# Sums of squares by token and inverses spread by a product in eleven norms of a two-block model on one Trainium2 core

## The chip, the cores and the metric

The kernel runs on one core of a Trainium2 chip. The metric is the device time of one execution in microseconds. Three runs of the kernel before gave 3436.9, 3438.56 and 3443.4 us, so its median is 3438.56 us.

## The reference, cut to what matters

512 tokens of 1024 features pass through two layers of token mixers and a gated FFN, then through a state-space block with a mixture of experts, and through a last norm. Everything is float32. The norms are what the change touches:

```python
def layer_norm(x, g, b):
    mu = jnp.mean(xf, axis=-1, keepdims=True)
    var = jnp.mean(jnp.square(xf - mu), axis=-1, keepdims=True)
    return (xf - mu) * lax.rsqrt(var + EPS) * g + b
def rmsnorm(h, w):
    return hf * lax.rsqrt(jnp.mean(hf * hf, axis=-1, keepdims=True) + RMS_EPS) * w
```

Layer norms stand at the input ("in"), behind the mixers of each layer ("ln1") and behind its FFN ("ln2"). The second block has root-mean-square norms ahead of its mixer ("x1"), ahead of the experts ("x2") and at the end ("final"). These six names stand for eight norms in an execution. In the mixers of each layer a 256-wide branch is layer-normed ("cfm"), and four branches of 256 features are rms-normed ("branch" 0 to 3).

## The kernel before, in words

An activation lies transposed: 128 partitions hold 128 features of each of 8 chunks, the free axis holds the 512 tokens (`sq[:, k, :]` is chunk k of the squares). The program of each engine is written out by hand; an engine takes its instructions in that order, and semaphore counts, found by building the program twice, join the engines.

A norm that stands alone goes like this. DVE takes off the mean (`centre`, L1896), ACT squares chunk after chunk (L1334), and PE sums over the features by a product of a 128x128 matrix of 1/1024 with the 128x512 squares, accumulated over the chunks (`norm`, `chunks`, `running`, `out2_var`; each product is issued in the helper `mm`, L605). So every partition of the PSUM bank holds the variance of all 512 tokens. ACT takes the root of it (128x512, `deviation`, L1326, behind a 1x1 probe that loads the table, L1323), DVE takes the reciprocal in place (128x512, `inverse`, L1887), and eight DVE operations multiply by gain and inverse (L1903, L1910). ACT adds the bias (L1342, L1521, L1584), and PE starts on the next products.

Each float32 product shows as two records of LDWEIGHTS and MATMUL. In "ln1" PE issues the products of one chunk of the modulation vector (`modulation`) right behind the sums of squares. In "x1" the squares come from ACT and DVE as "ln2" finishes. In "x2" four of the eight sums stand among the products of the mixer's output, and four behind them. In "final" PE adds up the experts' rows feature chunk by feature chunk, and the sums of squares follow two chunks behind.

In the mixers the squares of "cfm", branch 0 and branch 2 are ready early. Their sums stand on PE behind the last 64-column products of the gated linear attention (`variance`, L605), and ACT puts the three roots into `deviations`. When the attention matrix is whole ("amat"), DVE takes the reciprocal for "cfm" and scales it, ACT applies silu, DVE does branch 0, then the two halves of the gated branch ("gla", whose inverses need sums that PE makes behind the products "yb"), then branches 2, 3 and 1. PE meanwhile makes "yb", the two "gla" sums, and opens six banks of the mixing product; it takes branch 0 first, then 2, 3 and 1, as each is ready.

PSUM banks are taken in turn (`bank`), and a taker waits until the last holder's reader is done.

Of the kernel before, what the change touches and what calls it, by code (L numbers as in the profile page):

```python
# [136 lines left out]
def build(nc, io, marks, found):  # L137
    with ExitStack() as ctx:
# [152 lines left out]
        rs_tok = sb("rs_tok", [P, TB])  # L291
        probe = sb("probe", [P, 1])
        b_t = sq[:, 0:GROUPS, :]
        c_t = sq[:, GROUPS:2 * GROUPS, :]
# [20 lines left out]
        pooled = work[:, xw_at + 2 * T:xw_at + 6 * T].rearrange("p (r t) -> p r t", t=T)  # L315
        pool_raw = [a[:].rearrange("p a t -> p (a t)")[:, i * T:(i + 1) * T] for a in (padc, pads) for i in range(2)]

        def squares(width):
# [268 lines left out]
        def _(pe):  # L587
# [86 lines left out]
            def norm(tag, src, at, n, ones, center=True, width=T):  # L674
                if center and tag[0] == "in":
                    out = bank("mean", tag)
                    for k in range(n):
                        pe.wait_ge(s_x[k // 2], 16)
                        mm(out[:], ones, src[:, k, :], k == 0, k == n - 1, *(("mean", tag) if k == n - 1 else ()))
                if center and tag[0] == "cfm":  # L680
                    pe.wait_ge(dve_done, when("norm_in", tag))
                    chunks(("mean", tag), lambda k: ones, lambda k: src[:, k, :], n)
                chunks(("var", tag), lambda k: ones, lambda k: squares(width)[:, at + k, :], n, width=width,
                       ready=("square", tag))
                if ("var", tag) in MOD_AT_SPOT:
                    modulation(MOD_AT_SPOT["var", tag])

            def running(kind, tag, src, k, ready):
# [28 lines left out]
            for l in range(DEPTH):  # L717
# [89 lines left out]
                def variance(tag, rows_of):  # L807

                    chunks(("var", tag), lambda k: ones_mix, lambda k: rows_of[:, k, :], 2, ready=("square", tag))

# [144 lines left out]

            assert state["mod"] == MOD_CHUNKS
            for k in range(KD):
                running("var", ("x1",), sq, k, ("square", ("x1",)))

# [137 lines left out]

            def out2_var(m):

                pe.wait_ge(*reached("square", ("x2",), m))  # L1100
                mm(state["var"][:], ones_d, sq[:, m, :], m == 0, m == KD - 1, *((("var", ("x2",))) if m == KD - 1 else ()))

            def out2_products(half, outs, j, i):
# [16 lines left out]
            for half in range(2):  # L1120
                outs = [bank_in(4 * half + j, "out2", 4 * half + j) for j in range(4)]
                for i, k in enumerate(MIXED_ORDER):
                    if i % 8 == 0:
                        assert state["tile"] % 4 == 0
                        found[("out2_tiles", half, i // 8)] = ("tile", state["tile"])
                        for j in range(4):
                            loaded(base + 2 * (4 * half + j) + k // 8)
                    if i < MIXED - 2:
                        for j in range(4):
                            out2_products(half, outs, j, i)  # L1130
                    if i == 7:
                        used(4)
                    if half == 0 and 4 <= i + TURN_AHEAD < MIXED:
                        yt(i + TURN_AHEAD)
                    if half == 1 and i == 4:
                        state["var"] = bank_in(0, "var", ("x2",))
                    if half == 1 and i in (4, 6, 8, 10):
                        out2_var((i - 4) // 2)
                for j in range(4):
# [4 lines left out]
            for m in range(4, KD):  # L1144
                out2_var(m)
            state["job"] = 1
            w = tile().rearrange("p (k m) -> p k m", m=P)
            columns(("router",), w, lambda k: xT[:, k, :], EXPERTS, T, ("norm_out", ("x2",)))
# [145 lines left out]
            for m in range(KD):  # L1294
# [6 lines left out]
                for b in range(TB):  # L1301
                    mm(out[:, b * P:(b + 1) * P], h2[:, b, m * P:(m + 1) * P], ident, False, b == TB - 1,
                       *(("sums", m) if b == TB - 1 else ()))
                if m >= 2:
                    running("var", ("final",), sq, m - 2, ("square", ("final",)))
            for k in (KD - 2, KD - 1):
                running("var", ("final",), sq, k, ("square", ("final",)))


        @block.scalar  # L1310
        def _(act):
# [4 lines left out]
            def deviation(tag, eps="eps", width=T, scale=1.0, out=None):  # L1316

                if out is None:
                    if len(norms) >= 2:
                        act.wait_ge(dve_done, when("normed_all", norms[-2]))  # L1320
                    out = rstd[:, len(norms) % 2, 0:width]
                    norms.append(tag)
                nc.scalar.activation(probe[0:1, :], const("ones")[0:1, 0:1], ACT.Sqrt).then_inc(act_done, did.up())  # L1323
                act.wait_ge(pe_done, when("full", "var", tag))
# [31 lines left out]
            for l in range(DEPTH):  # L1356
# [85 lines left out]
                for j in range(TB):  # L1442
# [18 lines left out]
                    if j == TB - 1:  # L1461
                        for i, tag in enumerate((("cfm", l), ("branch", l, 0), ("branch", l, 2))):
                            deviation(tag, out=deviations[:, i, :])
                    for h in range(HEADS):
# [401 lines left out]
        def _(dve):  # L1866
# [14 lines left out]
            def inverse(tag, width=T, out=None):  # L1881

                if out is None:
                    out = rstd[:, len(norms) % 2, 0:width]
# [14 lines left out]
            def scaled(tag, dst, src, n, gcol, at=None):  # L1899

                inv = inverse(tag, out=at)
                for k in range(n):
                    nc.vector.scalar_tensor_tensor(out=dst[:, k, :], in0=src[:, k, :], scalar=gcol(k), in1=inv,  # L1903
                        op0=ALU.mult, op1=ALU.mult).then_inc(dve_done, did.up(("normed", tag, k), *([("normed_all",
                        tag)] if k == n - 1 else [])))

            def rms_scaled(tag, dst, src, gain, width=T):
                inv = inverse(tag, width)
                for k in range(KD):
                    nc.vector.scalar_tensor_tensor(out=dst[:, k, :], in0=src[:, k, :], scalar=gain(k), in1=inv,  # L1910
                        op0=ALU.mult, op1=ALU.mult).then_inc(dve_done, did.up(("normed", tag, k), *([("normed_all",
                        tag)] if k == KD - 1 else [])))

# [60 lines left out]
            for l in range(DEPTH):  # L1974
# [191 lines left out]
                nc.vector.memset(negmax[:, 0:1], 0.0).then_inc(dve_done, did.up(("amat", l)))  # L2166
                def branch(b, at=None):

                    dve.wait_ge(dve_done, did.n)
                    scaled(("branch", l, b), yn[:, 2 * b:2 * b + 2, :], y[:, 2 * b:2 * b + 2, :], 2,  # L2170
                           lambda k: col(l, "branch_g", 2 * b + k), at)

                scaled(("cfm", l), proj, proj, 2, lambda k: col(l, "cfm_g", k), deviations[:, 0, :])
# [755 lines left out]
```

## Time and profile before

| | |
|---|---|
| median of 3 runs | 3438.56 us |
| the profiled execution | 3444.45 us |
| its span in the trace | 3442.6 us |
| mean granted TensorE clock | 0.976 |
| busy: PE, DVE, ACT | 95%, 72%, 49% |

PE is TensorE's products, PEld its weight loads, DVE VectorE, ACT ScalarE. PEclk is the granted TensorE clock as a share of 2.4 GHz; 0.50 is the 1.2 GHz level. A line of the timeline gives start and length in us, engine, line, operation, tiles, shape, count, and in brackets the idle time before it with what ended it. Under a MATMUL, 128*128 is the weight tile and 128x512 the output.

### The profile page before, as it was taken

To read this page: it belongs to the slowest core of one execution; us is meant where nothing else is said; L and a number is where in the kernel's file an instruction comes from. 1 tells how busy PE (TensorE), PEld (TensorE's weight loads), DVE (VectorE), ACT (ScalarE), POOL (GpSimd) and SP (SyncE) were. 2 spreads that over 40 slices of the span, in tenths; PEclk is the share of its full clock that TensorE was granted. 3 is DMA by queue.
4 is the path that set the end of the run, shared out by engine and by line. 5 is a ranking of instruction groups with operands and counts; after the bars stand their busy time and mean duration, and the time that the engine had idled before them with its cause. 6 is when DMAs were issued, how large, how long until landed. Compare 5 with 4: busy or idle time off the path is not lost.

```text
span 3442.6 us, 43580 instructions
## 1 busy us (share of the span) xinstructions
PE 3278.4 (95%) x13510; PEld 2317.1 (67%) x13510; DVE 2461.8 (72%) x2995; ACT 1684.0 (49%) x2237; POOL 484.7 (14%) x625
## 2 busy tenths in 40 slices
PE   8989999999988999979999999799999999999997
PEld 3453677774453777756646657688878887878885
DVE  4874655454954746554548984799999999999996
ACT  3332433232341423232221133588888888878884
POOL 0000000000000000000000000233434433343340
PEclk9989999999989999999999999899999999999999
DMA  5111334331101443321110022699999999999995
GB/s 199 61 31 43 115 118 135 117 92 61 50 25 49 132 138 116 117 98 43 50 61 13 25 80 86 213 354 367 371 354 358 373 372 351 366 365 357 361 375 194
DMA packets 168015, 618.37 MB, mean 180 GB/s; under 512 B 18528, under 2 KB 18656, under 8 KB 167328
## 3 DMA queue, kind: packets, MB, share of 16 engines
q1 hardware_dynamic: 157232, 573.90, 46.3%
q0 software_dynamic: 10672, 43.00, 4.4%
q8 instruction: 69, 1.13, 0.1%
q14 instruction: 42, 0.34, 0.0%
HBM read 587.99 MB, written 28.84 MB: 179 GB/s over the span
## 4 chain that ended last, share of the span: by engine, by line
PE 79%; DVE 13%; issue 3%; ACT 2%; DMA 2%; POOL 0%; DVEq 0%; ACTq 0%; POOLq 0%; SPq 0%
PE bank L605 52%; PE bank L1241 24%; DVE w_part L2665 2%; DMA sb_ring<-in_w 2%; DVE sb_work L1925 1%; DVE sb_rstd L1887 1%; PE bank L1231 1%; PE bank L1192 1%; PE bank L1249 1%; DVE sb_work L2073 0%; DVE sb_work L2431 0%; DVE sb_work L2387 0%; DVE sb_work L2698 0%; ACT w_part L1790 0%; DVE sb_work L2693 0%
## 5 line engine op out<-in xcount | busy, mean ns | idle before, releaser
L2665 DVE TENSOR_TENSOR w_part<-sb_ring,w_part 128x1024 fp32r<-128x1024 f32 x762 | 889.8, 1225 | 65.0 <-ACT w_part L1790 64.3
L1790 ACT ACTIVATE w_part<-sb_ring 128x1024 fp32r<-128x1024 f32 x762 | 770.0, 1053 | 82.4 <-PE bank L1241 53.8
L1241 PE MATMUL bank<-w_part,xg_hi 128*128 128x512 f32 x2048 | 564.0, 397 | 0.0
L605 PE MATMUL bank<-h_hi,split_part 128*128 128x512 f32 x1408 | 444.4, 400 | 7.9 <-ACT h_hi L1521 7.9
L1241 PEld LDWEIGHTS bank<-w_part,xg_hi 128*128 128x128 f32 x2048 | 383.0, 188 | 89.1
L1241 PE MATMUL bank<-w_part,xg_lo 128*128 128x512 f32 x1024 | 321.0, 395 | 0.0
L605 PEld LDWEIGHTS bank<-h_hi,split_part 128*128 128x128 f32 x1408 | 265.7, 190 | 80.4 <-issue 15.6
L1241 PE MATMUL bank<-w_part,act_hi 128*128 128x512 f32 x1024 | 284.9, 400 | 2.0 <-DVE act_lo L2708 0.9
L605 PE MATMUL bank<-sb_hT,sb_ring 128*128 128x512 f32 x576 | 261.6, 612 | 11.7 <-ACT sb_hT L1342 11.7
L605 PE MATMUL bank<-h_lo,split_part 128*128 128x512 f32 x704 | 272.3, 394 | 0.0
L605 PE MATMUL bank<-act_hi_ff,split_part 128*128 128x512 f32 x704 | 229.1, 407 | 5.7 <-DVE act_lo_ff L2246 5.7
L1514 ACT ACTIVATE split_part<-sb_ring 128x1024 fp32r<-128x1024 f32 x136 | 142.6, 1051 | 178.0 <-PE bank L605 178.0
L1241 PEld LDWEIGHTS bank<-w_part,xg_lo 128*128 128x128 f32 x1024 | 192.6, 188 | 46.5
L605 PEld LDWEIGHTS bank<-sb_hT,sb_ring 128*128 128x128 f32 x576 | 112.8, 197 | 157.4 <-issue 155.3
L1241 PEld LDWEIGHTS bank<-w_part,act_hi 128*128 128x128 f32 x1024 | 187.4, 188 | 45.0 <-issue 3.9
L605 PE MATMUL bank<-sb_work 128*128 128x64 f32 (+7 forms) x1192 | 190.8, 351 | 27.9 <-DVE sb_work L2122 16.6
L605 PE MATMUL bank<-sb_work,sb_ring 128*128 128x512 f32 (+3 forms) x592 | 203.8, 499 | 10.6 <-DVE sb_work L1903 10.6
L1571 ACT ACTIVATE sb_work<-bank 128x512 f32<-128x512 f32 x88 | 52.8, 600 | 310.2 <-PE bank L605 296.6
L605 PE MATMUL bank<-sb_xT,sb_ring 128*128 128x512 f32 (+2 forms) x416 | 181.8, 621 | 11.7 <-ACT sb_xT L1342 11.7
L605 PEld LDWEIGHTS bank<-sb_work 128*128 128x128 f32 (+3 forms) x1192 | 136.2, 193 | 68.0 <-DVE sb_work L2122 19.1
L2204 DVE TENSOR_TENSOR split_part<-sb_ring,split_part 128x1024 fp32r<-128x1024 f32 x136 | 165.9, 1221 | 19.7 <-ACT split_part L1514 19.6
L605 PEld LDWEIGHTS bank<-sb_work,sb_ring 128*128 128x128 f32 (+2 forms) x592 | 111.7, 192 | 94.8 <-issue 75.1
(364 smaller groups left out, 4728.5 us busy)
## 6 DMA issues: line engine op xcount, KB each, us to landing
sb_ring<-in_w SPq DMA_DIRECT2D x768, 512.0 KB, 7.9
sb_ring<-in_wstream SPq DMA_DIRECT2D x304, 512.0 KB, 3.6
y_rows<-sb_padc POOLq DMA_DIRECT2D x1, 4096.0 KB, 17.7
sb_xT<-in_x SPq DMA_DIRECT2D x4, 512.0 KB, 7.2
x_rows<-sb_padc SPq DMA_DIRECT2D x1, 2048.0 KB, 9.8
residual<-sb_hT POOLq DMA_DIRECT2D x1, 2048.0 KB, 6.5
sb_hT<-residual POOLq DMA_DIRECT2D x1, 2048.0 KB, 8.1
x_rows<-sb_work SPq DMA_DIRECT2D x1, 2048.0 KB, 6.6
```

What stands on the lines that cost most here:

```text
L605: ins = nc.tensor.matmul(out, l, r, start=start, stop=stop)
L1192: ins = nc.tensor.transpose(out[:, k * P:(k + 1) * P], block_rows[:, (half * 4 + k) * P:(half * 4 + k + 1) * P], ident)
L1231: ins = nc.tensor.matmul(out[n][:], sel, biases[:, at + n * 512:at + (n + 1) * 512], start=True, stop=False)
L1241: ins = nc.tensor.matmul(out[n][:], l[:, k, :], r[:, n * 512:(n + 1) * 512], start=False, stop=(k, p) == (KD - 1, 2))
L1249: ins = nc.tensor.transpose(banks[6 + half][:, k * P:(k + 1) * P], u_part[:, half, k * P:(k + 1) * P], ident)
L1514: nc.scalar.activation(split_hi[t % NSPLIT], ring[:, n % RING, :], ACT.Copy).then_inc(act_done, did.up(("w_hi", l, t)))
L1571: nc.scalar.activation(ubuf[:, i % 4, 1:T + 1], bank_of("up", l, c, v)[:], ACT.Copy).then_inc(act_done, did.up(("free", "up", l, c, v), (" ...
L1790: nc.scalar.activation(w_hi[t % SPLITS], ring[:, t % RING, :], ACT.Copy).then_inc(s_hi, 1)
L1887: nc.vector.reciprocal(out, out).then_inc(dve_done, did.up())
L1925: nc.vector.scalar_tensor_tensor(out=dst[c], in0=a, scalar=b, in1=dst[c], op0=ALU.mult, op1=ALU.add).then_inc(dve_done, did.up())
L2204: nc.vector.tensor_tensor(split_lo[t % NSPLIT], ring[:, n % RING, :], split_hi[t % NSPLIT].bitcast(F32), ALU.subtract).then_inc(dve_done, ...
L2665: nc.vector.tensor_tensor(w_lo[t % SPLITS], ring[:, t % RING, :], w_hi[t % SPLITS].bitcast(F32), ALU.subtract).then_inc(s_lo, 1)
```

## The change

`BY_TOKEN` norms sum their squares by token: the squares are the stationary operand, 128 tokens at a time, and two columns of the 1/1024 matrix stream past. A chunk takes four such products where it took one wide one, and the variance of a token stands in its own partition, in a 128x8 block. ACT's root and DVE's reciprocal work on 128x8. DVE multiplies the identity by it into a 128x512 diagonal, and PE multiplies a matrix of ones by that, which puts the inverse of all tokens into every partition of a PSUM bank. The scaling reads it from there. The same is done in the mixers for "cfm" and branches 0 and 2 (`EARLY`), where the three products stand behind "yb", and branch 2 is scaled ahead of "gla" on DVE.

```diff
+            def token_var(tag, k):
+                pe.wait_ge(*reached("square", tag, k))
+                for b in range(TB):
+                    mm(state["var"][:, 2 * b:2 * b + 2], sq[:, k, b * P:(b + 1) * P], ones_d[:, 0:2], (k, b) == (0, 0), (k, b) == (KD - 1, TB - 1),
...
+            def spread_inverse(tag):
+                out = bank("inv", tag)
+                pe.wait_ge(dve_done, when("diag", tag))
+                mm(out[:], const("ones"), rstd[:, when("diag_slot", tag), :], True, True, "inv", tag)
...
-                chunks(("var", tag), lambda k: ones, lambda k: squares(width)[:, at + k, :], n, width=width,
-                       ready=("square", tag))
+                if tag[0] in BY_TOKEN:
+                    state["var"] = bank("var", tag)
+                    for k in range(n):
+                        token_var(tag, k)
...
                 if ("var", tag) in MOD_AT_SPOT:
                     modulation(MOD_AT_SPOT["var", tag])
+                if tag[0] in BY_TOKEN:
+                    spread_inverse(tag)
...
                 def variance(tag, rows_of):
+                    if early(tag) is not None:
+                        out = bank("var", tag)
+                        for k in range(2):
+                            pe.wait_ge(*reached("square", tag, k))
+                            for b in range(TB):
+                                mm(out[:, 2 * b:2 * b + 2], rows_of[:, k, b * P:(b + 1) * P], ones_mix[:, 0:2],
...
                     values(("yb", l, pair), vtok, lambda h, s: amat(h)[:, s, :], pair)
+                for kind in EARLY:
+                    tag = (kind[0], l) + kind[1:]
+                    out = bank("inv", tag)
+                    pe.wait_ge(dve_done, when("diag", tag))
+                    mm(out[:], const("ones"), deviations[:, early(tag), :], True, True, "inv", tag)
                 for c in range(2):
                     norm(("gla", l, c), sq, c, 1, const("heads64"), center=False)
...
             def inverse(tag, width=T, out=None):
+                if early(tag) is not None:
+                    dve.wait_ge(pe_done, when("full", "inv", tag))
+                    return bank_of("inv", tag)[:]
+                if tag[0] in BY_TOKEN:
...
+                    dve.wait_ge(act_done, when("deviation", tag))
+                    nc.vector.reciprocal(dev, dev).then_inc(dve_done, did.up())
+                    dve.wait_ge(dve_done, did.n)
+                    nc.vector.tensor_tensor(rstd[:, slot, :].rearrange("p (b t) -> p b t", t=P),
+                        const("ident").unsqueeze(1).to_broadcast([P, TB, P]), dev.rearrange("p (b n) -> p b n",
+                        n=2)[:, :, 0:1].to_broadcast([P, TB, P]), ALU.mult).then_inc(dve_done, did.up(("diag", tag)))
+                    dve.wait_ge(pe_done, when("full", "inv", tag))
+                    return bank_of("inv", tag)[:]
...
+                for i, kind in enumerate(EARLY):
...
+                    nc.vector.reciprocal(dev, dev).then_inc(dve_done, did.up())
+                    dve.wait_ge(dve_done, did.n)
+                    nc.vector.tensor_tensor(deviations[:, i, :].rearrange("p (b t) -> p b t", t=P),
...
-                branch(0, deviations[:, 1, :])
+                branch(0)
+                branch(2)
...
-                branch(2, deviations[:, 2, :])
                 branch(3)
                 branch(1)
...
+EARLY = (("cfm",), ("branch", 0), ("branch", 2))
+BY_TOKEN = ("in", "ln1", "ln2", "x1", "x2", "final")
```

`running("var", ...)` in "x1" and "final" and `out2_var` in "x2" become `token_var` at the same places, each followed by `spread_inverse`; in "x2" that comes ahead of the router's product. No transfer and nothing on the SP or POOL queue is changed.

## Rows read from the trace of the kernel before

**Rows 1.** The page: busy time, the clock over 40 slices, the chain by line

```profile
PE 3278.4 (95%) x13510; PEld 2317.1 (67%) x13510; DVE 2461.8 (72%) x2995; ACT 1684.0 (49%) x2237; POOL 484.7 (14%) x625
PEclk9989999999989999999999999899999999999999
PE bank L605 52%; PE bank L1241 24%; DVE w_part L2665 2%; DMA sb_ring<-in_w 2%; DVE sb_work L1925 1%; DVE sb_rstd L1887 1%; PE bank L1231 1%; PE bank L1192 1%; PE bank L1249 1%; DVE sb_work L2073 0%; DVE sb_work L2431 0%; DVE sb_work L2387 0%; DVE sb_work L2698 0%; ACT w_part L1790 0%; DVE sb_work L2693 0%
```

**Rows 2.** Timeline of one norm that stands alone, "ln2" of the first layer

```profile
766.69 4.87 DVE L1896 TENSOR_TENSOR sb_xT<-sb_xT,bank 128x512 f32<-128x512 f32 x8 [1.27 <-PE bank L605]
767.47 4.75 ACT L1334 ACTIVATE sb_sq<-sb_xT 128x512 f32<-128x512 f32 x8 [16.84 <-DVE sb_xT L1896]
768.25 7.11 PE L605 MATMUL bank<-sb_sq,sb_consts 128*128 128x512 f32 x16 [1.65 <-ACT sb_sq L1334]
...
775.39 0.69 ACT L1326 ACTIVATE sb_rstd<-bank,sb_consts 128x512 f32<-128x512 f32 x1 [1.65 <-PE bank L605]
776.11 3.35 DVE L1887 RECIPROCAL sb_rstd<-sb_rstd 128x512 f32<-128x512 f32 x1 [4.55 <-ACT sb_rstd L1326]
779.50 4.73 DVE L1903 SCALAR_TENSOR_TENSOR sb_xT<-sb_xT,sb_cols,sb_rstd 128x512 f32<-128x512 f32 x7
...
781.21 3.75 PE L605 MATMUL bank<-sb_hT,sb_ring 128*128 128x512 f32 x4 [5.86 <-ACT sb_hT L1342]
```

**Rows 3.** Timeline, the nearest operations to those that the change adds

```profile
2051.22 0.30 ACT L1722 ACTIVATE sb_rs_tok<-sb_sumsq,sb_consts 128x4 f32<-128x4 f32 x1
2053.39 0.17 DVE L2531 RECIPROCAL sb_rs_tok<-sb_rs_tok 128x4 f32<-128x4 f32 x1
...
1538.37 2.53 DVE L2292 TENSOR_TENSOR sb_sq<-sb_hT 128x512 f32<-128x512 f32 x4 [1.25 <-ACT sb_hT L1584]
...
3420.61 1.02 PE L605 MATMUL bank<-sb_sq,sb_consts 128*128 128x512 f32 x2
```

**Rows 4.** Timeline, products of few columns on PE: 32, 24 and 64

```profile
2177.24 4.83 PE L605 MATMUL bank<-sb_work,sb_consts 128*128 128x32 f32 x28 [1.16 <-DVE sb_work L2581]
...
1774.98 5.55 PE L605 MATMUL bank<-sb_work,sb_consts 128*128 128x24 f32 x26 [4.41 <-DVE sb_work L2338]
...
970.35 4.57 PE L605 MATMUL bank<-sb_work 128*128 128x64 f32 x48
980.28 8.70 PE L605 MATMUL bank<-sb_work 128*128 128x64 f32 x48 [5.36 <-DVE sb_work L2122]
```

**Rows 5.** Busy us of each engine by stretch, then granted clock, DMA share, GB/s

```profile
2177.10:2178.80 1.70, 1.56 (x14) 1.57 (x14) 1.14 (x5) 1.50 (x3) 0.00 (x0) 0.99 0.97 366
2178.80:2181.80 3.00, 3.00 (x16) 3.00 (x15) 0.00 (x0) 2.83 (x4) 0.00 (x0) 0.50 0.62 255
...
1776.00:1779.10 3.10, 3.10 (x17) 3.10 (x16) 0.00 (x0) 0.00 (x0) 0.00 (x0) 0.50 0.60 169
...
980.70:986.70 6.00, 6.00 (x30) 6.00 (x30) 4.59 (x8) 0.99 (x3) 0.00 (x0) 0.50 0.01 3
...
781.20:786.10 4.90, 4.89 (x6) 2.17 (x7) 3.69 (x6) 4.44 (x7) 0.00 (x0) 0.50 0.00 0
```

**Rows 6.** Timeline, around the other norms that stand alone: "ln1", "x1", "x2", "final"

```profile
364.25 1.91 PE L605 MATMUL bank<-sb_ring,sb_csil 128*2 128x256 f32 x32
...
1534.04 8.77 PE L605 MATMUL bank<-sb_sq,sb_consts 128*128 128x512 f32 x16 [6.46 <-ACT sb_sq L1588]
...
2155.43 3.59 PE L605 MATMUL bank<-sb_sq,sb_consts 128*128 128x512 f32 x8
...
3424.86 1.28 ACT L1323 ACT_TABLE_LOAD   x1
```

**Rows 7.** Timeline of the mixers of the first layer, from the early sums on

```profile
257.19 7.00 PE L605 MATMUL bank<-sb_work,sb_consts 128*128 128x512 f32 x12
...
275.52 3.60 PE L605 MATMUL bank<-sb_work 128*64 128x512 f32 x16
...
299.01 13.44 PE L605 MATMUL bank<-sb_work,sb_ring 128*128 128x512 f32 x24 [5.32 <-DVE sb_work L1903]
```

More of the change, by code:

```diff
@@ L316, in build, with early, by_token @@
         pool_raw = [a[:].rearrange("p a t -> p (a t)")[:, i * T:(i + 1) * T] for a in (padc, pads) for i in range(2)]
+        def early(tag):
+            kind = (tag[0],) + tag[2:]
+            return EARLY.index(kind) if kind in EARLY else None
+        def by_token(tag):
+            return tag[0] in BY_TOKEN or early(tag) is not None
         def squares(width):
@@ L682, in norm @@
                     chunks(("mean", tag), lambda k: ones, lambda k: src[:, k, :], n)
[L683 to L684 removed]
+                if tag[0] in BY_TOKEN:
+                    state["var"] = bank("var", tag)
+                    for k in range(n):
+                        token_var(tag, k)
+                else:
+                    chunks(("var", tag), lambda k: ones, lambda k: squares(width)[:, at + k, :], n, width=width,
+                           ready=("square", tag))
                 if ("var", tag) in MOD_AT_SPOT:
                     modulation(MOD_AT_SPOT["var", tag])
+                if tag[0] in BY_TOKEN:
[4 more added lines that the diff above has]
+                    mm(state["var"][:, 2 * b:2 * b + 2], sq[:, k, b * P:(b + 1) * P], ones_d[:, 0:2], (k, b) == (0, 0), (k, b) == (KD - 1, TB - 1),
+                       *(("var", tag) if (k, b) == (KD - 1, TB - 1) else ()))
+            def spread_inverse(tag):
+                out = bank("inv", tag)
+                pe.wait_ge(dve_done, when("diag", tag))
+                mm(out[:], const("ones"), rstd[:, when("diag_slot", tag), :], True, True, "inv", tag)
             def running(kind, tag, src, k, ready):
@@ L956, in _ @@
             assert state["mod"] == MOD_CHUNKS
+            state["var"] = bank("var", ("x1",))
             for k in range(KD):
-                running("var", ("x1",), sq, k, ("square", ("x1",)))
+                token_var(("x1",), k)
+            spread_inverse(("x1",))
             def turn(c):
@@ L1303, in _ @@
                        *(("sums", m) if b == TB - 1 else ()))
+                if m == 2:
+                    state["var"] = bank("var", ("final",))
                 if m >= 2:
-                    running("var", ("final",), sq, m - 2, ("square", ("final",)))
+                    token_var(("final",), m - 2)
             for k in (KD - 2, KD - 1):
-                running("var", ("final",), sq, k, ("square", ("final",)))
+                token_var(("final",), k)
+            spread_inverse(("final",))
         @block.scalar
@@ L1320, in deviation @@
                         act.wait_ge(dve_done, when("normed_all", norms[-2]))
-                    out = rstd[:, len(norms) % 2, 0:width]
+                    out = dev_tok[:, len(norms) % 2, :] if tag[0] in BY_TOKEN else rstd[:, len(norms) % 2, 0:width]
                     norms.append(tag)
+                if by_token(tag):
+                    width = 2 * TB
                 nc.scalar.activation(probe[0:1, :], const("ones")[0:1, 0:1], ACT.Sqrt).then_inc(act_done, did.up())
@@ L1462, in _ @@
                         for i, tag in enumerate((("cfm", l), ("branch", l, 0), ("branch", l, 2))):
-                            deviation(tag, out=deviations[:, i, :])
+                            deviation(tag, out=dev_tok[:, 2 + i, :])
                     for h in range(HEADS):
@@ L2166, in _, with branch @@
                 nc.vector.memset(negmax[:, 0:1], 0.0).then_inc(dve_done, did.up(("amat", l)))
-                def branch(b, at=None):
+                def branch(b):
                     dve.wait_ge(dve_done, did.n)
                     scaled(("branch", l, b), yn[:, 2 * b:2 * b + 2, :], y[:, 2 * b:2 * b + 2, :], 2,
-                           lambda k: col(l, "branch_g", 2 * b + k), at)
-                scaled(("cfm", l), proj, proj, 2, lambda k: col(l, "cfm_g", k), deviations[:, 0, :])
+                           lambda k: col(l, "branch_g", 2 * b + k))
+                for i, kind in enumerate(EARLY):
+                    tag, dev = (kind[0], l) + kind[1:], dev_tok[:, 2 + i, :]
+                    dve.wait_ge(act_done, when("deviation", tag))
+                    nc.vector.reciprocal(dev, dev).then_inc(dve_done, did.up())
+                    dve.wait_ge(dve_done, did.n)
+                    nc.vector.tensor_tensor(deviations[:, i, :].rearrange("p (b t) -> p b t", t=P),
+                        const("ident").unsqueeze(1).to_broadcast([P, TB, P]), dev.rearrange("p (b n) -> p b n",
+                        n=2)[:, :, 0:1].to_broadcast([P, TB, P]), ALU.mult).then_inc(dve_done, did.up(("diag", tag)))
+                scaled(("cfm", l), proj, proj, 2, lambda k: col(l, "cfm_g", k))
                 dve.wait_ge(act_done, when("norm_out", ("cfm", l), 1))
-                branch(0, deviations[:, 1, :])
+                branch(0)
+                branch(2)
                 for c in range(2):
```

20 lines of the change are left out of this document (13 added, 7 removed).

## The prediction, made before the changed kernel was run

> **What bounds the kernel now.** I read the page first. PE is busy for 95% of the span and carries most of the chain that ended last, and the granted clock is near full in all slices; DVE's reciprocal on `sb_rstd` is 1% of the chain [rows 1]. So the change can win only in the short places where PE stands still for a norm, and it can lose only where PE itself takes longer. The timeline of one such place shows both parts [rows 2]. The sums of squares hold PE for 7.11 us, though ACT's squares take 4.75, so PE is the bound there. Then come root, reciprocal and scaling, one behind the other: from 775.39 to 779.50, 4.11 us, 3.35 of them the reciprocal. PE stands idle for 5.86 us and starts again at 781.21. The busy time by stretch adds that it starts at the 1.2 GHz level and keeps that until 786.1 [rows 5].
>
> **The new chain.** The root works on 128x8. The nearest root, of 128x4, took 0.30 us and the nearest reciprocal 0.17 [rows 3]; below, neither can be under nothing, above, neither reaches the wide ones' 0.69 and 3.35 [rows 2], and 8 elements are nearest to 4, so I take 0.30 and 0.18. The diagonal is a 128x512 DVE operation; four of these took 2.53 us, so 0.65 [rows 3]. The spreading product is one wide float32 product, two records: 1.02 us at the full level [rows 3], and 1.9 at half, half of the 3.75 that four records took behind the idle gap [rows 2]. Five hand-overs of 0.04, the gap between root and reciprocal in rows 2, make 0.2. Together 2.35 us at full level or 3.2 at half, where 4.11 stood: a gain of 1.75 or 0.9 per norm. The scaling then reads PSUM; the centring does so already and takes no longer for one chunk than the scaling from SBUF does (4.87 for eight, 4.73 for seven, rows 2), so nothing for that.
>
> **The sums by token.** A chunk was one wide product and becomes four of two columns, eight records. Rows 4 and 5 show what a record of few columns costs: 14 of 32 columns from 2177.24 to 2178.80 make 0.11 us each at the full level; 30 of 64 columns in 6.00 us at half make 0.20, and as the first and the last of them reach over the edges, 0.21. These do not go with the columns (24, 32 and 64 pace alike), so two columns cost the same. A stretch of 64 records is then 7.1 us at the full level, as long as the 7.11 before, and 13.4 at half. So the level decides.
>
> What the rows show of it: the 32-column products started at full after a wait of 1.16 us and fell to half 1.56 us later, while they ran back to back with PE busy all the time; the 24-column ones started after a wait of 4.41 us and fell 1.02 us later, at 1776.00 [rows 4, 5]. Once low, products of 64 columns, 6 us of them without a gap, did not bring the level back, and 24 and 32 columns did not either [rows 5]. Against this stands one stretch of 64 columns that began without a wait and ran at full for its 4.57 us, where the same 48 records took 8.70 after a wait of 5.36 [rows 4]. The new stretch has two columns and begins after a wait of 1.65 us [rows 2]: it is nearer to the 32- and 24-column rows. Bounds: it falls at once (13.4 us, +6.3) or never (0). I take a fall 2.0 us in, a little later than the two seen: 18 records at 0.11, 46 at 0.21, 11.6 us, +4.5.
>
> **The sum, place by place.**
> - "in" and the two "ln2": +4.5 in the sums, -0.9 in the chain (its product runs at half), +3.6 each, 10.8.
> - The two "ln1": the modulation products, 1.91 us at full [rows 6], stand ahead of the spreading product on PE, and before the change they lay beside the reciprocal. At half they take 3.8, and 1.9 for the spread behind them make 5.7 against 4.11: a wait that replaces the one removed, with the FFN's first products queued behind it. That is +1.6, or nothing if the modulation's wide products bring the level back early; +1.0 taken, with the 4.5 +5.5 each, 11.0.
> - "x1": its sums begin behind an idle gap of 6.46 us and took 8.77 [rows 6]. All 64 records at half are 13.4: +4.6, with the chain +3.7.
> - "x2": four chunks lie among dense wide products and cost about what they did (eight records of 0.11 against two of 0.44, the 7.11 us shared out, rows 2); the last four took 3.59 us [rows 6] behind dense work, so the fall comes late: +0.4, chain -0.9, -0.5 in sum.
> - "final": the root waits for its table load at 3424.86 [rows 6], not for the sums. Chain -1.75, and 0.3 allowed for the eight chunks in the loop, in which PE has no gap: -1.4.
> - Mixers: the early sums took 7.00 us at first half and then full level [rows 7]. As 48 records at half they take 10.1, +3.1, and the wide products behind them now pay the way back to full level, which the wide sums had paid before: 7.00 against 12 records of 0.44, 1.7 us. Against this, branch 2 is scaled before PE opens the mixing product, so the 5.32 us of idle time ahead of 299.01 go, and with them the slow start of the products behind it (13.44 us for 24 records, 10.6 at 0.44) [rows 7]. But the inverses stand on PE behind the last "yb" products [rows 7]. DVE waits for them with "cfm" and everything behind it; ACT's silu of "cfm" waits for DVE, and the copies of "yb", from which the "gla" sums come, are queued behind that silu. I put it at 4 us. -5.3 -2.8 +4 +3.1 +1.7 is +0.7; I take +1.2 a layer, as the idle gap around the inverses may cost some level too; bounds -4 (no fall) and +5 (no gain from the order): 2.4.
>
> What costs nothing: the three small reciprocals and diagonals in the mixers (some 2.6 us of DVE) lie beside "yb", whose second half alone is 3.60 us of PE [rows 7]; without that cover they would be on the path. Scaling branch 2 earlier, 1.4 us of DVE, lies in DVE's wait for the "gla" roots. Each new bank waits for a reader eight takers back, done long since; in the mixers the last opened bank waits for branch 2 to be scaled, 1.4 us behind branch 0, and PE is then still at the "gla" sums. No DMA, SP or POOL instruction moves.
>
> Sum: 10.8 + 11.0 + 3.7 - 0.5 - 1.4 + 2.4 = **+26.0 us**. Against the profiled execution's 3444.45 that is 3470.5; that execution lies 5.9 above the median of the runs, 3438.56, so I forecast 3464.6 for the median.
>
> **Rivals.**
> A, faster: the level stays at full through the sums. For it: PE has no gap in them, and the 64-column stretch at 970.35 kept its level [rows 4]. Against it: the falls within 32- and 24-column products [rows 4, 5]. It decides if sums by token run at 0.11 to their end. Then the sums cost nothing; four norms gain 1.75 and "x2" as much, "final" 1.4; "ln1" gains 1.1 each, as the modulation's 1.91 and a spread of 1.02 hold it to 3.0; mixers -2.5 each; and the slow start behind the norms (4.9 us at half, 2.45 lost, rows 5) may go in about half of five places, -6. Sum: -8.75 - 1.4 - 2.2 - 5 - 6, about -23, 3415.
>
> The Trainium skill, "TensorE: Matmul & The Clock Gate", section "HAM oscillation — how this bites in real kernels", puts the fall of the clock down to idle gaps between bursts of products. The trace agrees for the gap ahead of 781.21; by that rule alone a stretch without a gap keeps its level, and the time would be A's.
>
> B, no difference: the fall comes 5 us or more into a stretch. Then 45 records run at full and 19 at half, 9.0 us, +1.9, less 0.9 to 1.75 for the chain; with "x2", "final" and the mixers at -3 in all the sum is within 5 us: 3441. Against it: the falls seen came after 1.0 and 1.6 us.
>
> C, slower still: the level is at half from the first record, because the wait before the stretch already brings it down. Five stretches cost 1.8 more, "x2" 2.7, and the mixers' bound of +5 holds: +19, 3484. For it: "x1" and the mixers begin so; against it: elsewhere wide products ran up to 1.65 us before, and at 768.25 the level was still full, since 16 records took 7.11.
>
> **Chances.** Forecast 0.80, A 0.09, B 0.05, C 0.06. Within the forecast, a fall after 1 us adds 0.9 in five places, 4.5, and one after 4 us takes off 1.7, 8.5; the mixers' bounds add 7.6 or take off 10.4. Both low ends at once would be 3445.7, both high ends 3476.7. To reach into C the range ends at 3481; A and B stay outside: 3447 to 3481. About 0.2%, 6.9 us, is what a measurement here can tell from no change. Faster is A, 0.09; same is B, 0.05; slower is the forecast and C, 0.86.
>
> **What would show it.** In the profile after: two-column products on `sb_sq` at 0.11 and then 0.21 us apart, a granted clock of 0.50 inside the sums of "in", "ln1", "ln2" and "x1", and sums of 11 to 13 us there; root to scaling in 2.3 to 3.2 us; in "ln1" the spread behind the modulation; in the mixers no idle gap between the products of branch 0 and branch 2, and early sums of about 10 us. The prediction is wrong if the sums by token hold the full level (A), or if the mixers' new order gives much more or less than the 7 to 8 us per layer it can take away.

## The result, and the profile after

The changed kernel took 3478.27 us (median of 4 runs, 3473.76 to 3480.51) where the kernel before took 3440.94 (4 runs, 3436.9 to 3443.4): a ratio of 1.0105, 95% interval 1.0086 to 1.0123 (the two medians alone give 1.0108), so slower by 37.3 us. The profiled execution took 3473.76 us with a span of 3472.0. It lies 4.5 us under its median, and the profiled execution of before 3.5 above its own, so the two traces are 29.3 us apart. Of the page of after, busy time, the clock over 40 slices and the start of the chain by line:

```profile
PE 3339.4 (96%) x13994; PEld 2402.0 (69%) x13994; DVE 2424.1 (70%) x3009; ACT 1678.2 (48%) x2237; POOL 501.3 (14%) x625
PEclk8989899999989899998999999899999999999999
PE bank L615 54%; PE bank L1283 25%; DVE w_part L2736 2%; DMA sb_ring<-in_w 1%; DVE sb_work L1988 1%; PE bank L1273 1%; PE bank L1234 1%; PE bank L1291 1%; DVE sb_work L2502 0%; DVE sb_work L2136 0%; DVE sb_work L2458 0%; ACT w_part L1837 0%; DVE sb_work L2769 0%; DVE sb_work L2764 0%; PE bank L1013 0%
```

Against [rows 1] PE is busy 61 us longer and DVE 38 us less. The reciprocal on `sb_rstd` has left the start of the chain, and products on PE (now L615) have gone from 52 to 54% of it. The 40 slices show an 8 for the clock seven times, where before had three; the four new ones hold "in", the two "ln1" and "x1".

The timeline of the norm of [rows 2], "ln2" of the first layer:

```profile
779.42 10.53 PE L615 MATMUL bank<-sb_consts,sb_sq 128*128 128x2 f32 x64 [1.65 <-ACT sb_sq L1381]
...
789.99 0.27 ACT L1373 ACTIVATE sb_dev_tok<-bank,sb_consts 128x8 f32<-128x8 f32 x1 [5.08 <-PE bank L615]
790.29 0.20 DVE L1939 RECIPROCAL sb_dev_tok<-sb_dev_tok 128x8 f32<-128x8 f32 x1 [7.55 <-ACT sb_dev_tok L1373]
790.53 0.69 DVE L1941 TENSOR_TENSOR sb_rstd<-sb_consts,sb_dev_tok 128x512 f32<-128x512 f32 x1
...
791.36 2.04 PE L615 MATMUL bank<-sb_rstd,sb_consts 128*128 128x512 f32 x2 [1.41 <-DVE sb_rstd L1941]
793.45 2.72 DVE L1966 SCALAR_TENSOR_TENSOR sb_xT<-sb_xT,sb_cols,bank 128x512 f32<-128x512 f32 x4 [2.23 <-PE bank L615]
```

Root to scaling is now 3.46 us where 4.11 stood, with the spreading product at 2.04, which is what it costs at half level (1.10 at full, below). The sums before it went from 7.11 to 10.53. The busy time by stretch, with the granted clock, says why (first two rows this norm, then "ln2" and "x1" of the second layer; columns are stretch and length, busy us of PE, PEld, DVE, ACT and POOL, clock, DMA share, GB/s):

```profile
779.50:782.90 3.40, 3.40 (x32) 3.40 (x32) 3.24 (x6) 3.40 (x7) 0.00 (x0) 1.00 0.05 20
783.10:789.90 6.80, 6.80 (x33) 6.76 (x32) 0.00 (x0) 1.78 (x3) 0.00 (x0) 0.50 0.00 0
...
1545.10:1547.50 2.40, 2.40 (x22) 2.40 (x23) 2.40 (x5) 2.40 (x5) 0.00 (x0) 1.00 0.07 24
1547.70:1556.50 8.80, 8.80 (x42) 8.77 (x42) 0.68 (x2) 1.44 (x4) 0.00 (x0) 0.50 0.00 0
1562.40:1576.10 13.70, 13.70 (x64) 13.66 (x64) 5.54 (x9) 6.09 (x11) 0.54 (x1) 0.50 0.37 154
```

PE has no gap in any of these stretches, as the profile counts its busy time. In the first, 32 records take 3.40 us, 0.11 each, then the granted clock drops to 1.2 GHz with PE still busy all the time, and the rest run at 0.21. "x1" lies at half from end to end.

### The profile page after: what moved, and what is told of

Read it like the earlier page. It is cut to its first block, busy times and chain, and to the rows that moved or that the text cites. A ratio compares the mean times of both kernels' runs of the same rounds, so it can differ in the third digit from the quotient of the medians.

```text
span 3472.0 us, 44576 instructions
## 1 busy us (share of the span) xinstructions
PE 3339.4 (96%) x13994; PEld 2402.0 (69%) x13994; DVE 2424.1 (70%) x3009; ACT 1678.2 (48%) x2237; POOL 501.3 (14%) x625
## 4 chain that ended last, share of the span: by engine, by line
PE 82%; DVE 11%; issue 3%; ACT 2%; DMA 2%; POOL 0%; DVEq 0%; POOLq 0%; ACTq 0%; SPq 0%
PE bank L615 54%; PE bank L1283 25%; DVE w_part L2736 2%; DMA sb_ring<-in_w 1%; DVE sb_work L1988 1%; PE bank L1273 1%; PE bank L1234 1%; PE bank L1291 1%; DVE sb_work L2502 0%; DVE sb_work L2136 0%; DVE sb_work L2458 0%; ACT w_part L1837 0%; DVE sb_work L2769 0%; DVE sb_work L2764 0%; PE bank L1013 0%
## 5 line engine op out<-in xcount | busy, mean ns | idle before, releaser
L615 PE MATMUL bank<-h_hi,split_part 128*128 128x512 f32 x1408 | 445.8, 401 | 4.2 <-ACT h_hi L1568 4.0
L615 PEld LDWEIGHTS bank<-h_hi,split_part 128*128 128x128 f32 x1408 | 266.7, 191 | 78.7 <-issue 12.7
L615 PE MATMUL bank<-h_lo,split_part 128*128 128x512 f32 x704 | 272.3, 394 | 0.0
L615 PE MATMUL bank<-sb_hT,sb_ring 128*128 128x512 f32 x576 | 264.4, 617 | 3.5 <-ACT sb_hT L1389 3.5
L615 PE MATMUL bank<-act_hi_ff,split_part 128*128 128x512 f32 x704 | 227.0, 403 | 5.7 <-DVE act_lo_ff L2317 5.7
L615 PE MATMUL bank<-sb_work 128*128 128x64 f32 (+7 forms) x1192 | 195.2, 359 | 26.9 <-DVE sb_work L2185 16.6
L615 PEld LDWEIGHTS bank<-sb_hT,sb_ring 128*128 128x128 f32 x576 | 114.0, 199 | 153.3 <-issue 150.5
L615 PE MATMUL bank<-sb_work,sb_ring 128*128 128x512 f32 (+3 forms) x592 | 198.4, 489 | 0.0
L615 PE MATMUL bank<-sb_xT,sb_ring 128*128 128x512 f32 (+2 forms) x416 | 181.8, 616 | 3.5 <-ACT sb_xT L1389 3.5
L615 PEld LDWEIGHTS bank<-sb_work 128*128 128x128 f32 (+3 forms) x1192 | 137.6, 196 | 67.1 <-DVE sb_work L2185 19.1
L615 PEld LDWEIGHTS bank<-sb_work,sb_ring 128*128 128x128 f32 (+2 forms) x592 | 110.1, 189 | 80.6 <-issue 73.1
```

The source lines that it names most:

```text
L615: ins = nc.tensor.matmul(out, l, r, start=start, stop=stop)
```

## The experiments

Each time is a median, and each ratio is taken against runs of the kernel before on the same chip (medians 3439.91, 3441.89, 3441.13 and 3441.18 us for the four groups of runs). The theory, 'level' in the expectations: the sums are longer because few columns stream in each product, and the clock falls in them. The first rival, 'waits': the new waits cost the time (spread behind the diagonal, modulation ahead of it, the new order in the mixers), and the clock only follows.

**More columns, the same waits.** Each product of the sums streams 128 columns of the 1/1024 matrix, and ACT's root reads two of each block. Products, order, waits and the 128x8 root stay.

```diff
-                    mm(state["var"][:, 2 * b:2 * b + 2], sq[:, k, b * P:(b + 1) * P], ones_d[:, 0:2], ...
+                    mm(state["var"][:, STREAM * b:STREAM * (b + 1)], sq[:, k, b * P:(b + 1) * P], ones_d[:, 0:STREAM], ...
...
+STREAM, STREAM_EARLY = 128, 128
```

> Sums by token as in the changed kernel, but 128 columns of the 1/1024 matrix stream past each block of squares instead of 2: as many records, more columns. Theory 'level' (products of two columns let the granted clock fall to 1.2 GHz, and all else is small): the sums of the norms that stand alone go from 10.5 to 13.8 us back to 7 to 9 us, granted clock near 1.00 in them, the early sums in the mixers from 10.35 to 7 or 8, root to scaling at 2.3 us; in all 40 to 55 us less than the changed kernel's 3478, that is 3423 to 3438. Rival 'waits' (the extra hand-overs through PE, the modulation ahead of the spread and the new order in the mixers cost the time; the columns do not matter): 3478, within 7 us, or slower as more columns stream.

Measured: 3427.12 us, ratio 0.9959 (0.9944 to 0.9974), faster than the kernel before. In the timeline of this kernel, "ln2" of the first layer again:

```profile
761.36 7.38 PE L615 MATMUL bank<-sb_consts,sb_sq 128*128 128x128 f32 x64 [1.65 <-ACT sb_sq L1384]
...
768.78 0.27 ACT L1376 ACTIVATE sb_dev_tok<-bank,sb_consts 128x8 f32<-128x8 f32 x1 [1.93 <-PE bank L615]
769.08 0.20 DVE L1942 RECIPROCAL sb_dev_tok<-sb_dev_tok 128x8 f32<-128x8 f32 x1 [4.41 <-ACT sb_dev_tok L1376]
...
770.16 1.10 PE L615 MATMUL bank<-sb_rstd,sb_consts 128*128 128x512 f32 x2 [1.41 <-DVE sb_rstd L1944]
771.29 5.36 DVE L1969 SCALAR_TENSOR_TENSOR sb_xT<-sb_xT,sb_cols,bank 128x512 f32<-128x512 f32 x8 [1.28 <-PE bank L615]
```

Its busy time by stretch:

```profile
763.50:772.50 9.00, 6.34 (x49) 5.35 (x48) 3.28 (x6) 3.96 (x8) 0.00 (x0) 1.00 0.00 0
772.80:776.20 3.40, 3.20 (x4) 1.51 (x5) 3.40 (x6) 3.40 (x7) 0.00 (x0) 0.50 0.00 0
```

64 times the columns take less time: 7.38 us at full level to the end. Root to scaling is 2.51 us. The fall comes behind the norm, where PE waits, and lasts 3.4 us where before had 6.8. The waits as such are not what the change costs.

In "x1" the level did fall, and came back. Its sums begin at 1522.83 and took 9.20 us; their busy time by stretch:

```profile
1522.83:1523.70 0.87, 0.87 (x8) 0.87 (x8) 0.87 (x2) 0.84 (x2) 0.00 (x0) 1.00 0.00 0
1523.80:1527.10 3.30, 3.30 (x16) 3.09 (x15) 2.07 (x4) 3.24 (x7) 0.00 (x0) 0.50 0.00 0
1527.30:1532.00 4.70, 4.70 (x43) 4.53 (x41) 2.38 (x4) 1.75 (x4) 0.54 (x1) 1.00 0.42 167
```

The 128-column records ran at full again after some 3.4 us at half, with PE busy all the while; in the same place the two-column ones stayed at half for all of their 13.79 us.

**32 columns**, by the same edit with another width.

```diff
+STREAM, STREAM_EARLY = 32, 32
```

> The same with 32 columns. 'level': as the 32-column products of the kernel before fell to half too, the level falls in the sums as with two columns: 3478 within 8 us, sums of 10.5 to 13.8 us. If a little more streaming is already enough, it comes out like the 128-column kernel. 'waits': 3478 within 7 us too; this run tells only how many columns it takes.

Measured: 3475.09 us, ratio 1.0095 (1.008 to 1.0111): as with two, in the time and in the sums (table below).

**64 columns**, likewise.

```diff
+STREAM, STREAM_EARLY = 64, 64
```

> 64 columns stream in each product of the sums, in all eleven norms. The theory of the granted clock, by columns that stream: if 64 are enough to hold it at 2.4 GHz, the sums take 7.1 to 7.4 us and the time is that of 128 columns, 3425 to 3430 us; if it falls inside the sums as with 2 and 32, they take 11 to 13 us and the time is 3470 to 3480 us; a time between says that it falls later, or in some of the stretches alone. The theory of waits alone gives the same sums with any number of columns, which the runs with 32 and 128 speak against.

Measured: 3472.56 us, ratio 1.0097 (1.008 to 1.0115). By its time this too is as with two columns. In its trace the level fell in some stretches alone (the profiled execution took 3466.7 us, near the fastest of the six, so what the stretches that held are worth does not show in the median). In its busy time by stretch, "in" (first row) and "ln1" of the first layer (the other two):

```profile
17.60:24.80 7.20, 7.20 (x64) 7.14 (x64) 3.34 (x6) 5.49 (x9) 0.00 (x0) 1.00 0.67 267
354.90:355.70 0.80, 0.80 (x8) 0.80 (x9) 0.80 (x3) 0.80 (x2) 0.00 (x0) 1.00 0.23 92
355.80:367.80 12.00, 12.00 (x61) 11.88 (x64) 2.33 (x4) 3.09 (x7) 0.00 (x0) 0.50 0.01 2
```

The same 64 records, begun after the same wait of 1.65 to 1.67 us, ran at full to their end in one place and at half from 0.9 us on in the other. The lengths of the sums (us) in these traces, in brackets the time to the fall, where it was read:

| sums of | 2 columns | 2, a second profile | 32 | 64 | 128 |
|---|---|---|---|---|---|
| "in" | 13.20 (0.7) | 10.64 (3.5) | 13.16 | 7.36 (none) | 7.41 |
| "ln1", layer 0 | 12.69 (1.2) | 12.64 (1.3) | 12.75 | 13.02 (0.9) | 7.38 |
| "ln2", layer 0 | 10.53 (3.6) | 13.60 (0.2) | 10.64 | 12.23 (1.8) | 7.38 |
| "ln1", layer 1 | 12.61 (1.3) | 12.56 (1.4) | 12.71 | 12.77 (1.2) | 7.38 |
| "ln2", layer 1 | 11.50 (2.5) | 11.43 (2.6) | 11.65 | 7.33 (none) | 7.38 |
| "x1" | 13.79 (at half) | 13.78 (at half) | 13.83 | 13.89 (at half) | 9.20 |

With two columns, in the two profiles of the changed kernel and the four of the runs below that keep two columns, the level fell in every one of the 30 stretches of the first five places, 0.2 to 3.6 us in. With 128 columns, in this trace and the two below in which the eight norms have them, it fell in none of 15.

**The mixers as before**, the eight norms as in the changed kernel.

```diff
-EARLY = (("cfm",), ("branch", 0), ("branch", 2))
+EARLY = ()
...
-                branch(0)
-                branch(2)
+                branch(0, deviations[:, 1, :])
...
+                branch(2, deviations[:, 2, :])
```

> The mixers as before the change (wide early sums, reciprocals of 3.35 us, branch 2 behind gla); the eight norms that stand alone as in the changed kernel. 'level': the traces put the mixers' part at some 1 us in the first and 4 us in the second layer, so 4 to 7 us less than the changed kernel, 3471 to 3474. 'waits' with the order in the mixers as the main cost: 15 us less or more, 3463 or under.

Measured: 3475.5 us, ratio 1.0095 (1.0078 to 1.0112), which overlaps that of the changed kernel; the time lies just above the 3471 to 3474 of 'level' and far from the 3463 of the rival. The eight norms carry the loss; the mixers are a matter of a few us either way.

**The spread ahead of the modulation** in "ln1".

```diff
-                if ("var", tag) in MOD_AT_SPOT:
-                    modulation(MOD_AT_SPOT["var", tag])
                 if tag[0] in BY_TOKEN:
                     spread_inverse(tag)
+                if ("var", tag) in MOD_AT_SPOT:
+                    modulation(MOD_AT_SPOT["var", tag])
```

> In the two ln1 norms the spreading product goes ahead of the modulation products. 'level': the scaling starts 2 to 3 us earlier after the sums (3.2 us instead of 5.7), but the modulation then runs at half ahead of the FFN's first products, so little is won: 0 to 4 us less than 3478, sums still 12 to 13 us. 'waits': the wait behind the modulation was a main cost: 8 us less or more, 3470 or under.

Measured: 3470.5 us, ratio 1.0082 (1.0064 to 1.01): 8 us less than the changed kernel, where 'level' had expected 0 to 4, and at the edge of what 'waits' asked for. The interval still overlapped the changed kernel's, so the run alone left it open. The traces part behind the sums. Timeline of PE in the changed kernel, from the modulation of the first layer on:

```profile
374.57 3.59 PE L615 MATMUL bank<-sb_ring,sb_csil 128*2 128x256 f32 x32
378.09 2.08 PE L615 MATMUL bank<-sb_rstd,sb_consts 128*128 128x512 f32 x2
381.85 1.07 PE L615 MATMUL bank<-h_hi,split_part 128*128 128x512 f32 x2 [1.69 <-ACT h_hi L1568]
...
383.74 10.53 PE L615 MATMUL bank<-h_hi,split_part 128*128 128x512 f32 x29 [0.16 <-ACT h_hi L1568]
394.11 3.87 PE L615 MATMUL bank<-h_lo,split_part 128*128 128x512 f32 x16
```

The same in the kernel with the spread first:

```profile
380.14 2.04 PE L615 MATMUL bank<-sb_rstd,sb_consts 128*128 128x512 f32 x2 [1.41 <-DVE sb_rstd L1941]
382.11 3.12 PE L615 MATMUL bank<-sb_ring,sb_csil 128*2 128x256 f32 x32
385.16 1.75 PE L615 MATMUL bank<-h_hi,split_part 128*128 128x512 f32 x5
...
388.39 6.06 PE L615 MATMUL bank<-h_hi,split_part 128*128 128x512 f32 x25 [0.16 <-ACT h_hi L1568]
394.28 3.87 PE L615 MATMUL bank<-h_lo,split_part 128*128 128x512 f32 x16
```

From the end of the sums to the first product on `h_lo` it is 19.5 us in the first (374.64 to 394.11) and 15.6 in the second (378.73 to 394.28). The products on `h_hi` are the difference: 10.53 us for 29 against 6.06 for 25. The granted clock of those stretches, changed kernel:

```profile
383.70:390.40 6.70, 6.66 (x14) 4.31 (x15) 6.70 (x11) 6.67 (x11) 0.00 (x0) 0.50 0.80 304
```

and with the spread first:

```profile
384.70:394.20 9.50, 8.97 (x44) 6.01 (x37) 9.50 (x16) 8.66 (x14) 0.00 (x0) 1.00 0.62 221
```

With the modulation first, PE stands 1.69 us between spread and FFN, and a second stretch of half level follows; with the spread first the modulation fills that wait, and the level stays. The second layer shows the same (19.6 and 15.6 us). Two more runs asked whether those 4 us a layer arrive in the time:

> The run with the spread ahead of the modulation in ln1 once more, for its time beside the kernel before: it gave 1.0082 of it, the changed kernel 1.0105 and 1.0103. If the 8 us of the two ln1 norms arrive in the time, the ratio is 1.007 to 1.009 again; if that run was a low draw, 1.0095 to 1.011.

Measured: 3465.1 us, ratio 1.0077 (1.0064 to 1.0091), 15.5 us in both layers.

> Two columns in the sums of the eight norms, mixers as in the kernel before, and in ln1 the spreading product ahead of the modulation's products. In the traces so far the stretch from the end of the sums of ln1 to the first wide product on h_lo took 19.6 us with the modulation first and 15.6 with the spread first, in both layers, and the second stretch of half level behind it was there with the modulation first alone. If those 4 us arrive in the time, two of them go against the run with the mixers as before (3475.5): 3466 to 3470 us, and the stretch takes 15.6 us again. If they are given back further on, 3473 to 3478 us.

Measured: 3459.74 us, ratio 1.0054 (1.0041 to 1.0067), apart from the 1.0095 (1.0078 to 1.0112) of the run with the mixers as before and the modulation first, and 15.6 us again in both layers, where that run had 18.3 and 18.5. It lies under the range expected; by the profiled executions the two are 6.6 us apart, by the medians 16. The profiled execution was the slowest of its five (3470.91), and what lies between is not explained.

The 4 us a layer do arrive: the eight executions of the changed kernel average 3477.4 us, the twelve with the spread first alone changed 3468.2. So the order of modulation and spread was a cost, mostly by way of the second stretch at half level: the first product on `h_hi` comes only 0.8 us sooner after the sums (7.2 and 6.4 us), and the rest lies in the products behind it.

**128 columns, taken apart.** The spread first, the mixers as before, and the mixers alone:

```diff
+STREAM, STREAM_EARLY = 128, 128
...
-BY_TOKEN = ("in", "ln1", "ln2", "x1", "x2", "final")
+BY_TOKEN = ()
```

(the last two lines in the run of the mixers alone, with the sums of "x1", "x2" and "final" as before; in the run with the mixers as before, `EARLY = ()`).

> 128 columns in all eleven sums, and in ln1 the spreading product ahead of the modulation's products. If the 1.9 us of modulation lie on the path from root to scaling, two of them go: 3427 - 4 = 3423 us. If the spread waits for root, reciprocal and diagonal for as long as the modulation takes, the modulation was hidden and only moves behind the spread: 3425 to 3429 us, no difference from 128 columns with the modulation first.

Measured: 3422.05 us, ratio 0.9936 (0.9923 to 0.9949), the fastest of all, but not apart from 128 columns with the modulation first. By the traces the two run alike, within 1.3 us, up to the experts: with the level held the place of the spread matters little.

> The eight norms that stand alone with sums that stream 128 columns, the three of each mixing as in the kernel before. If the mixers are worth what the trace with 128 columns everywhere shows (4.9 us in layer 0, about 2 us in layer 1), the time is 3427 + 5 to 7 = 3432 to 3434 us. If the gain of that run came from the eight norms alone, and the mixers are worth nothing, it is 3425 to 3429 us. The sums of the eight stay at 7.1 to 7.4 us in either case.

Measured: 3432.28 us, ratio 0.9977 (0.9966 to 0.9988), the first of the two expectations. The eight norms alone win some 8 us; the 5 us to the run with all eleven lie within the two intervals.

> The eight norms as in the kernel before, the three of each mixing by token with 128 columns. By the offsets of the run with 128 columns everywhere the mixers give 4.9 us in layer 0 and about 2 us in layer 1: 3440 - 7 = 3433 us (3430 to 3436). If they gain only in the company of the others, 3438 to 3441 us.

Measured: 3441.44 us, ratio 1.0 (0.9991 to 1.0008): the second of the two expectations. In company the mixers seemed worth 5 us, alone nothing. The trace of this run shows gains in the mixers again, 4.0 and 1.5 us, but its execution lies 8 us above the median of its runs; of the 7 us read from offsets nothing is left in the time, so here offsets over one stretch overstated what arrived.

**Both kernels once more**, for a second profile.

> The kernel before once more, for a second profile of it. If the 4 us that the changed kernel loses in the state-space scan, where no edit lies, belong to the execution and not to the change, this profile too shows other half-level stretches between 1700 and 1900 us than the first one's single 6.83 us, and stands up to 5 us off the first there. If they are the change's, the stretch repeats within 1 us. The median is the known 3440 us.

Measured: 3440.17 us, ratio 0.9996 (0.9985 to 1.0007). Up to 1700 us this profile keeps within 1 us of the first. In the scan it has two stretches of half level where the first had one of 6.8 us:

```profile
1771.80:1782.00 10.20, 7.82 (x28) 6.63 (x29) 1.65 (x4) 3.65 (x7) 0.00 (x0) 0.50 0.16 51
1809.30:1812.70 3.40, 3.40 (x8) 1.87 (x7) 2.34 (x4) 0.00 (x0) 0.00 (x0) 0.51 0.02 5
```

and it loses 2.1 us against the first there, 0.9 of which come back by the end of the scan: more than the 1 us that would have tied the loss to the change, and less than the 4 us to be explained.

> The changed kernel once more, for a second profile and more runs of it. Terms that belong to the change repeat within about 2 us, the distance over which a fall of the clock can come earlier or later in a stretch: input norm +4 to +6, ln1 +5 to +8 each, ln2 +3 to +5 in the first layer, ln2 with x1 +6 to +9 in the second; mixers -1 to +2 in layer 0 and 0 to +5 in layer 1. The median is 3474 to 3480 us.

Measured: 3478.21 us, ratio 1.0103 (1.0077 to 1.0129). Some of the terms left their bands: "in" gave +3.0, "ln2" of the first layer +6.0, the mixers of layer 0 +3.8, and "ln1" of the second layer just (+8.1). So one place moves by some 3 us between executions, and the fall of the clock by up to 3.4 us (3.6 and 0.2 us into "ln2" of the first layer), where about 2 had been expected.

## Why the prediction was right, and where its sum was short

The direction, the mechanism and the range held: 37.3 us slower against 26.0 forecast, 3478.27 in 3447 to 3481. That the range held is luck in part: 3476.7 was what both high ends of the forecast's own terms gave, the rest of the range was there to reach into rival C, which did not come. How the terms came out, read as the time of the same DVE and ACT instructions in after minus before, at both ends of a place:

| place | forecast | first profile | second profile |
|---|---|---|---|
| "in" | +3.6 | +4.6 | +3.0 |
| mixers, layer 0 | +1.2 | +1.1 | +3.8 |
| "ln1", layer 0 | +5.5 | +8.0 | +7.9 |
| "ln2", layer 0 | +3.6 | +2.8 | +6.0 |
| mixers, layer 1 | +1.2 | +4.3 | +4.3 |
| "ln1", layer 1 | +5.5 | +8.1 | +8.1 |
| "ln2", layer 1, and "x1" | +7.3 | +7.3 | +7.3 |
| between these places | 0 | -4.1 | -5.8 |
| scan | 0 | +4.0 | +4.1 |
| "x2" | -0.5 | -1.6 | -1.7 |
| experts | 0 | -4.4 | -6.5 |
| "final" | -1.4 | -0.5 | -0.5 |

- **The sums by token.** Right in pace (0.11 and 0.21 us a record) and in kind. The fall came 0.2 to 3.6 us in, 1.8 in the mean of the ten stretches (forecast 2.0), and the five stretches took 12.1 us in the mean (forecast 11.6). So close a mean was luck too, as 2.0 was set from two falls and single ones moved by 3 us. Choosing the 32- and 24-column rows over the 64-column stretch at 970.35 [rows 4] was the step that decided the sign, and 64 columns did go both ways.
- **The new chain.** 2.51 us at full (forecast 2.35) and 3.46 at half (3.2): right in kind, the forecast 0.2 to 0.3 us too low.
- **"ln1" is the term that was mis-sized.** Root to scaling took 5.53 us (374.68 to 380.21), near the 5.7 forecast, and the sums +5.6. What the prediction put at "+1.6, or nothing if the modulation's wide products bring the level back early" measured +2.4: the stretch from sums to `h_lo` was 17.1 us before (364.3 to 381.42). They did bring the level back, at 380.2, but PE then waited 1.69 us, and the level fell a second time. The prediction had the FFN's products queued behind the wait, and not their level. The two "ln1" came to 16.1 us where 11.0 stood, 5 of the 11 us by which the forecast fell short. With the spread ahead of the modulation the stretch takes 15.6, and the two come to 8.1.
- **The mixers.** The gap ahead of branch 2 went as forecast (-5.32), and with it the slow start: 24 records in 10.46 us where 13.44 stood [rows 7]. The timeline of PE in the first layer of the changed kernel:

```profile
260.80 10.35 PE L615 MATMUL bank<-sb_consts,sb_work 128*128 128x2 f32 x48
271.07 1.66 PE L615 MATMUL bank<-sb_work 32*128 32x384 f32 x8
272.67 7.98 PE L615 MATMUL bank<-sb_hT,sb_ring 128*128 128x512 f32 x16
...
287.60 2.84 PE L615 MATMUL bank<-sb_work,sb_consts 128*128 128x512 f32 x6
292.43 1.10 PE L615 MATMUL bank<-sb_sq,sb_consts 128*128 128x512 f32 x2 [1.99 <-ACT sb_sq L1544]
...
294.71 10.46 PE L615 MATMUL bank<-sb_work,sb_ring 128*128 128x512 f32 x24
305.01 1.88 PE L615 MATMUL bank<-sb_work,sb_consts 128*128 128x512 f32 x4
306.73 10.46 PE L615 MATMUL bank<-sb_work,sb_ring 128*128 128x512 f32 x24
```

  The early sums took 10.35 (forecast 10.1). From the last "yb" product to the first of the mixing product it is 7.1 us (287.60 to 294.71) where 2.45 stood (279.06 to 281.51 in the trace before), +4.7, and +5.6 in the second layer, where the forecast had 4. The way back to full level cost 1.6 us here and 2.8 in the second layer (forecast 1.7). So the new order gains 3.6 and 2.4 us, and the sums with the way back cost 4.9 and 6.7: less is gained and more is paid in the second layer, which makes its +4.3.
- **The scan** was not forecast to move, and no edit lies there. Both profiles of the changed kernel lose 4 us in it and have three stretches of half level there. The second profile of before loses 1.2 by its end, two columns with the spread first 0.7 in both profiles, and the mixers alone with 128 columns 5.7, with three such stretches too and the sums of the eight norms as before. So it does not go with two-column sums; what it goes with stays open. In the experts the second profile of before is some 4 us faster than the first, with no edit at all. The two traces are 29.3 us apart and the medians 37.3; no trace places the 8 us between.
- **Rival A.** The Trainium skill, "TensorE: Matmul & The Clock Gate", section "HAM oscillation — how this bites in real kernels", puts the fall down to idle gaps between bursts. The trace of after does not agree: in the five gapless stretches the level fell with PE busy without a break, and 128 columns with the same waits ahead kept it. Gapless is by the busy time of the profile, in which the ends of products are modelled; whether the array stands still between products of two columns, no view here tells. A's sign was one edit away: with the level held the kernel is faster, by some 13 us (3427.12 against 3439.91) and not the 23 that A put together.
- **B and C.** In the ten stretches no fall came later than 3.6 us, so B's 5 us were not met. C's half level from the first record was seen in "x1" and in the mixers, where the forecast had it too.

## What to carry to other kernels

Price a stretch of products by its records and by the level that it will run at: PE busy without a gap is no sign that the clock stays, so read the granted clock inside the nearest stretches with as few columns. Where the output has room, stream more columns than are needed and read only those that are; here that turned 1% slower into 0.4% faster (0.6% with the spread first, which is not apart from 0.4). After a stretch at half level look one wait further: a short stand of PE behind it can bring a second one.

## What the runs showed of the hardware that was not expected

- The 64 records of 32 float32 products with 2 columns took 10.5 to 13.6 us and those with 128 columns 7.38 to 7.41, as the first ran partly at 1.2 GHz and the second at 2.4.
- In "x1" products of 128 columns came back from 1.2 to 2.4 GHz with PE busy throughout (16 records in 3.30 us, then 43 in 4.70); two-column ones in the same place ran at 1.2 GHz for all of their 13.79 us.
- The same 64-column sums, with PE busy throughout, held 2.4 GHz in "in" and in "ln2" of the second layer and fell to 1.2 GHz 0.9 to 1.8 us into the other three that began at full.
- The fall of the clock in one and the same place moved between executions: 0.7 and 3.5 us into "in", 3.6 and 0.2 us into "ln2" of the first layer, worth up to 3.1 us of the length of one stretch.
